# A decoder layer on eight cores: most of the weights' low parts made by VectorE, and four stages in a new order

**Profile.** One profiled execution on the slowest core, in us unless ns is written; L12 is line 12 of the kernel. 1 busy time (PEld: TensorE's weight loads), 2 busy tenths in 40 slices (PEclk: granted clock), 3 DMA queues, 4 the chain that ended last, 5 costly groups with the idle time before them and its releaser, 6 DMA issues.

```text
span 1476.5 us, 22484 instructions; the slowest of 8 cores (1466.6 to 1476.5 us)
## 1 busy us (share of the span) xinstructions
PE 1372.6 (93%) x9201; PEld 1318.4 (89%) x9201; DVE 768.0 (52%) x1123; ACT 591.0 (40%) x843; POOL 688.9 (47%) x310
## 2 busy tenths in 40 slices
PE   6999999999989899898999999999699997889887
PEld 6999999999989899898998888999588887889887
DVE  3232322235955829567213226766635574757775
ACT  5334332235424334243224116453444553454443
POOL 3545555573646556374343333335322123536662
PEclk9999999999999999999999999999899998789999
DMA  7544444423534435243642322231121113636662
GB/s 207 169 137 129 122 130 121 120 72 110 145 100 117 129 102 143 86 139 106 173 143 63 100 86 72 67 106 58 43 72 58 44 32 107 221 99 223 216 217 74
DMA packets 51998, 171.80 MB, mean 116 GB/s; under 512 B 7860, under 2 KB 10548, under 8 KB 51896
## 3 DMA queue, kind: packets, MB, share of 16 engines
q1 hardware_dynamic: 46528, 158.82, 35.6%
q0 software_dynamic: 2304, 8.39, 1.8%
q10 hardware_dynamic: 3064, 3.16, 1.0%
HBM read 167.92 MB, written 2.42 MB: 115 GB/s over the span
## 4 chain that ended last, share of the span: by engine, by line
PE 76%; DVE 13%; issue 5%; ACT 3%; POOL 2%; DMA 1%; SPq 0%; DVEq 0%; ACTq 0%
PE ps L441 32%; PE ps L758 9%; PE ps L454 7%; PE ps L564 6%; PE ps L456 3%; PE ps L900 3%; PE ps L1565 2%; DVE taps L983 2%; POOL wl L401 2%; PE ps L1384 1%; PE ps L1852 1%; PE ps L1556 1%; DVE eb L1693 1%; DMA raw<-in_w_tiles 1%; ACT wh L396 1%
## 5 line engine op out<-in xcount | busy, mean ns | idle before, releaser
L401 POOL TENSOR_TENSOR wl<-raw,wh 128x1024 fp32r<-128x1024 f32 x227 | 560.6, 2485 | 616.5 <-ACT wh L396 616.2
L396 ACT CAST wh<-raw 128x1024 fp32r<-128x1024 f32 x238 | 244.8, 1045 | 289.8 <-PE ps L758 115.9
L441 PE MATMUL ps<-xb,wh 128*128 128x320 f32 x1408 | 266.1, 310 | 0.0
L441 PEld LDWEIGHTS ps<-xb,wh 128*128 128x128 f32 x1408 | 220.4, 188 | 4.7 <-issue 4.0
L441 PE MATMUL ps<-xa,wh 128*128 128x388 f32 x800 | 206.8, 340 | 0.0
L441 PE MATMUL ps<-xb,wl 128*128 128x320 f32 x704 | 160.4, 309 | 0.0
L441 PEld LDWEIGHTS ps<-xa,wh 128*128 128x128 f32 x800 | 146.0, 188 | 0.0
L983 DVE SCALAR_TENSOR_TENSOR taps<-glu,wdw,taps 128x162 f32<-128x162 f32 x224 | 146.0, 722 | 0.0
L441 PE MATMUL ps<-xa,wl 128*128 128x388 f32 x400 | 136.0, 340 | 0.0
L833 DVE TENSOR_TENSOR acc_b<-acc_b,ps 128x640 f32<-128x640 f32 x80 | 65.7, 821 | 118.2 <-PE ps L758 118.2
L441 PEld LDWEIGHTS ps<-xb,wl 128*128 128x128 f32 x704 | 117.9, 188 | 0.0
(11 more groups left out here) (293 smaller groups left out, 2970.9 us busy)
## 6 DMA issues: line engine op xcount, KB each, us to landing
raw<-in_w_tiles SPq DMA_DIRECT2D x262, 512.0 KB, 3.9
raw_more<-in_w_tiles SPq DMA_DIRECT2D x32, 512.0 KB, 4.7
acc_b<-in_xb_t SPq DMA_DIRECT2D x8, 320.0 KB, 4.2
acc_a<-in_xa_t SPq DMA_DIRECT2D x8, 194.0 KB, 7.9
x_scratch<-cy ACTq DMA_DIRECT2D x1, 528.0 KB, 2.7
out_k_t<-ka ACTq DMA_DIRECT2D x1, 528.0 KB, 9.3
x1o<-x_scratch ACTq DMA_DIRECT2D x1, 528.0 KB, 6.1
out_y_t<-x1o ACTq DMA_DIRECT2D x2, 264.0 KB, 2.1
```

What stands on the lines that cost most here:

```text
L396: act.copy(high(n), raw_tile(n)).then_inc(S["w_high"], 1)
L401: eng.tensor_tensor(low(n), raw_tile(n), high(n).bitcast(F32), ALU.subtract) \
L441: mm = pe.matmul(out, w(n, kb * P, (kb + 1) * P), x[:, part, kb, cols], start=(kb == 0 and k == 0), stop=(kb == KB - 1 and k == 2))
```

**Timings so far.**

- median of three timed runs: 1480.38 us (1477.95 to 1480.58)
- the profiled execution: 1478.25 us
- its slowest core's span: 1476.5 us
- spans of the other cores: 1466.6 to 1474.0 us
- low parts on GpSimd, all: 259
- low parts on VectorE, all: 35

**Reference program.**

```python
x <- LN1(alpha*x + 0.5*SwiGLU_1(x))
h = x @ w_in                       # q | k | v | conv_in | gates
beta[t,s] = sigmoid(q_t.k_s/sqrt(d) + b_sb[h])
A[t,s] = beta[t,s] * prod_{s<j<t} (1 - beta[t,j])
B = conv module(conv_in)           # GLU -> causal depthwise conv w=31 -> LN -> swish -> pointwise
mix = (sigmoid(g_a) * (A @ w_proj_a) + sigmoid(g_b) * B) @ w_out
x <- LN2(alpha*x + mix)
x <- LN3(alpha*x + 0.5*SwiGLU_2(x))
```

**Modification.**

**Who makes the low parts.** A function `low_by` takes the place of the list. VectorE makes those of the near projections' slots except the two tiles of each down projection and the tile behind them (17 of 20 in a period of four slots), those of the first three far key tiles and the first value tile, and all from the last two pb tiles (`PB_LATE` = 6) on. That is 159 of 294, and 12 tiles of the far attention stay with GpSimd, as all of the near attention and the first feed-forward but the first three tiles do. VectorE comes up to a tile with `lows_dve`, as GpSimd does with `lows_to`.

```diff
-LOW_BY = ["dve" if n < 3 or n >= RING_GROWS + 2 and n % 5 in (1, 3) else "pool" for n in range(W_END)]
+def low_by(n):
+
+    if n < 3 or PLACE["kb", 0] <= n <= PLACE["kb", 1] + 2 or n >= PLACE["pb", PB_LATE]:
+        return "dve"
+    if CONV_FIRST <= n < CONV_END:
+        return "pool" if STREAM[n][0] == "db" or STREAM[n - 1][0] == "db" else "dve"
+    return "pool"
...
+        def lows_dve(dve, end):
+
+            for n in range(dve_lows[0], min(end, W_END)):
+                if LOW_BY[n] == "dve":
+                    low_part(dve, n)
+            dve_lows[0] = max(dve_lows[0], end)
```

```diff
+        def conv_odd_dve(dve, s):
...
+            prodb_dve(dve, j)
+            lows_dve(dve, n + 5)
+            take(dve, i, 2)
+            lob_dve(dve, j)
+            lows_dve(dve, n + 6)
+            take(dve, i, 3)
+            lows_dve(dve, n + 7)
+            take(dve, i, 4)
+            lows_dve(dve, n + 8)
+            if s % 4 == 3:
+                for k in range(TAPS_EVEN, TAPS_EVEN + TAPS_ODD):
+                    tap(dve, i, k)
+                addb_dve(dve, s // 4)
+                lows_dve(dve, n + 10)
+                last_taps(dve, i, TAPS_EVEN + TAPS_ODD)
```

```diff
             for kb in range(KB):
                 pe.wait_ge(S["b_x1_lo"], kb + 1)
                 keys(0, (0, 1), kb)
-                if kb == 3:
-                    var(1)
-            tile_ready(pe, PLACE["kb", 2])
-            for kb in range(KB):
-                keys(0, (2,), kb)
-            pe.wait_ge(S["pb_sum"], KB)
+                if 2 <= kb < 6:
+                    var(1, (2 * kb - 4, 2 * kb - 3))
             for kb in range(KB):
                 pe.wait_ge(S["b_x1_lo"], KB + kb + 1)
-                keys(1, (0, 1, 2), kb)
+                keys(1, (0, 1), kb)
...
+            for kb in range(KB):
+                high_x(0, (kb,))
+                squares(1, (kb,))
```

```diff
-SCORE_AT = (0, 2, 3, 5, 7, 9, 10, 12, 14, 15, 17, 18, 20, 21, 23, 24)
-TURN_AT = (4, 5, 7, 9, 11, 12, 14, 16, 17, 19, 20, 22, 23, 25, 26, 28)
-PAIR_AT = (6, 10, 14, 17, 25, 26, 30, 30)
+SCORE_AT = (0, 2, 4, 5, 7, 9, 11, 12, 14, 15, 18, 20, 21, 23, 24, 26)
+TURN_AT = (4, 6, 7, 9, 11, 13, 14, 16, 17, 20, 22, 23, 25, 26, 28, 29)
+PAIR_AT = (8, 10, 17, 18, 28, 29, 32, 32)
...
+                if t == len(STEPS) - 1:
+                    lo_part(dve, ax, cy, 2, slice(0, KB - 2))
+            for m in (KB - 2, KB - 1):
+                add_pair(m)
+            lows_dve(dve, W_PA + 1)
+            lo_part(dve, ax, cy, 3, slice(KB - 2, KB))
+            lows_dve(dve, W_PA + 2)
+            pb_dve(dve, PB_LATE)
+            pb_dve(dve, PB_LATE + 1)
+            lows_dve(dve, W_PA + 3)
```

```diff
                 both_halves(dve, hbuf[:, j % 2, :], 2 * (j % 2), NQ).then_inc(S["g_sum"], 1)
+                n = W_FF2 + KB + 3 * j - 3
+                lows_dve(dve, n + 1)
...
                 both_halves(dve, h, 2 * (j % 2) + 1, NQ).then_inc(S["u_sum"], 1)
+                lows_dve(dve, n + 2)
...
+                lows_dve(dve, n + 3)
                 dve.wait_ge(S["h_hi"], j + 1)
                 dve.tensor_tensor(hx[:, j % 3, 1, :], h, hx[:, j % 3, 0, :].bitcast(F32), ALU.subtract) \
                     .then_inc(S["h_lo"], 1)
-                for n in range(3 * j - 4, 3 * j - 1):
-                    if n >= 0:
-                        low_dve(dve, W_FF2 + KB + n)
```

More of the change, by code:

```diff
@@ L95, in stream @@
         tiles += [("db", 2 * g), ("db", 2 * g + 1)]
[L96 removed]
+    tiles += [("pb", t) for t in range(PB_EARLY, PB_LATE)]
     tiles += [("kb", m) for m in range(K_FIRST)]
@@ new lines, in last_taps @@
+        def last_taps(dve, i, first):
+            tap0 = (CW + 2) * i
+            for j in range(first, CW - 1):
+                tap(dve, i, j)
+            dve.wait_ge(S["tap_done"], tap0 + CW - 1)
+            dve.tensor_tensor(taps[:, 0, :], taps[:, 0, :], taps[:, 1, :], ALU.add).then_inc(S["tap_done"], 1)
+            if i == 0:
+                dve.wait_ge(S["x1_saved"], 16)
+            j = CW - 1
+            dve.wait_ge(S["tap_done"], tap0 + CW)
+            for dst, lo, n in ((cy[:, i, 0:P], 0, P), (cy[:, i, P:NQ], GP, DQ)):
+                dve.scalar_tensor_tensor(out=dst, in0=glu[:, j + lo:j + lo + n], scalar=wdw[:, i, j:j + 1],
+                                         in1=taps[:, 0, lo:lo + n], op0=ALU.mult, op1=ALU.add) \
+                    .then_inc(S["tap_done"], 1)
```

358 lines of the change are left out of this document (194 added, 164 removed).

**Effect.** New time over old: 0.940, so faster.

The changed kernel takes 0.940 of the time before, 95% interval 0.938 to 0.9425. The profiled one took 1391.04 us (span 1388.9), which is 87.2 under the profiled execution before; the prediction said 90.3 less, 1388.

The account below looks back on a forecast made before the run. TensorE was taken as the bound, its waits and low clock as what could be won. Terms 38 + 3.8 + 16.9 + 9.7 + 5.9 + 16 = 90.3 off 1478.25 gave 1388 us, range 1374 to 1416 (about 0.8).

Parts of the forecast that it names:

- Price of a low part on VectorE: All stages: a low part takes VectorE 1.22 us against GpSimd's 2.40, with 3.41 kept as upper bound.
- Rival C: Feed-forward and projections: low parts on VectorE cost more than 1.22 us, up to 3.41; about 1580 us; chance 0.05.
- Convolution, -38: Four convolution periods: TensorE's waits and clock loss go, 9.5 us each, as taps fall to 0.31 us.
- Gap, -23.9: Last down projection to far attention: far attention starts 23.9 us earlier; -16.9 net of one key tile moved behind.
- now both key tiles are made low by VectorE: Gap: both low parts made at about 1039 and 1042, before the normalisation finishes, so keys start with its first block.
- Far attention, -9.7: Far stage: 9.7 us of TensorE's 15.6 us idle time and clock loss go; bounds 2 and 15.
- the prediction's sign of being wrong: Far attention: the prediction is wrong if this stage, with 12 low parts on GpSimd, keeps its waits.
- Projections, -5.9: End of far stage to second feed-forward: 66.7 us becomes 60.8, two moved pb tiles included; bounds +8 to -12.
- Second feed-forward, -16: Second feed-forward: VectorE's cycle of 6.0 to 6.1 us matches TensorE's 6.04; 156.7 us becomes 140.7; bounds +2 to -21.
- near attention: Near attention: two pb tiles of 1.88 us leave for the end of the far stage, -3.8 us there.
- A: Tail: VectorE saturated, a cycle of 7.1 us gives the old feed-forward time, total 1410 us; chance 0.14.
- B: Convolution: the new order leaves a wait, half of each 9.5 us stays, total 1407 us; chance 0.12.

Follow-up runs that it names:

- e1: Changed kernel, but GpSimd makes all low parts of the convolution's slots again, the new order kept: 1402.1 us, ratio 0.947 to the kernel before.
- e3: Changed kernel, but eight taps of each odd convolution slot stand ahead of its first low part and take again: 1402.2 us, ratio 0.947.
- e5: Changed kernel, but GpSimd makes the convolution's low parts and eight taps of each odd slot stand ahead of the takes: ratio 0.959, convolution 354.6 us.
- e2: Changed kernel, plus useless GpSimd subtractions beside VectorE's low parts in the convolution: 1449.7 us, ratio 0.978.
- e7: Changed kernel, but GpSimd makes the low parts of the first three far key tiles and first value tile: ratio 0.941, gap 36.8 us.
- e4: Changed kernel, but VectorE also makes the far attention's 12 low parts: 1397.3 us, ratio 0.9425, far stage 146.0 us.
- e6: Changed kernel, but from the last two pb tiles on GpSimd makes three of five low parts again, the new order kept: 1422.1 us, ratio 0.9615.
- e10: Changed kernel, plus one unused VectorE subtraction in each of the second feed-forward's 22 blocks: ratio 0.956, that stage 151.4 us.
- e8: Changed kernel with all its new orders, but every low part made by the engine that made it before the change: 1422.6 us, ratio 0.962.
- e11: Changed kernel, but GpSimd makes the third low part of each second feed-forward block: ratio 0.950, that stage 145.7 us.

**Why the prediction came out, point by point.**

*Price of a low part on VectorE.* 1.22, measured 1.22 (median 1222 ns of 101; no one of them over 1228). Rival C fell with it.

*Convolution, -38, measured -36.0.* What was to be seen came: no wait, 81.6 us a period, clock 1.00, taps of 0.31 where GpSimd rests. The reason given was half right. The prediction made the gain hang on the low parts' move ("the taps' excess goes with GpSimd's work"); e1 shows that the takes' new place alone gives it with the taps still slow, e3 that the move alone gives it with the old place, e5 that one is needed. The warning beside it, that with taps of 1.39 us the convolution would be VectorE's (78 us of taps in a period), took the slowest group for all: the 224 taps took 146.0 us before the change, 0.65 each, and 120.5 in e1, where VectorE was busy for only 59.9 us of a period of 82.15. Even in e2 the taps were 35.0 us of the 95.3. That TensorE does come to wait for VectorE when it has low parts and held taps is what e2 shows.

*Gap, -23.9 for the start of the far attention, measured -20.8.* The step "now both key tiles are made low by VectorE" names the wrong cause: e7 has them from GpSimd in time, and ScalarE's rows show why. The sizes: keys after 12.9 us, not 11.7, mainly because one multiplication of `sig_b` met the last GpSimd low part and took 2.00 us, not 0.30 (the prediction had allowed up to one microsecond); and from keys to the second half 13.0, not 10.8, because its variances were spread to the sixth key block and rstd waited for the last of them (ScalarE stood 3.10 us for it). With 0.3 won behind that, 1.2 + 2.2 - 0.3 are the 3.1 us.

*Far attention, -9.7 net of the key tile, measured -5.6.* This and the feed-forward are the largest misses. "About two thirds" of idle time and clock loss was a choice between 2 and 15, not a sum, and of GpSimd's low parts it looked at the last alone. The wait of 4.80 us went as forecast, but the prediction's sign of being wrong, that the far stage keeps its waits, came in part (5.4 of 8.2 us). A pair of GpSimd low parts in the middle, at 1105.6, still held a chain: e4 gets 3.6 us by removing the twelve, all of it around that pair (28.3 us and not 31.9 for the same work), and 5.6 + 3.6 = 9.2 would have been the term.

*Projections, -5.9, measured -7.4.* VectorE is the bound there as said: its rows stand without a gap from 1196 to 1213, and what follows a low part starts 1.14 us after it. The prediction's terms (51, 2.4 and 6.8) add up to 60.2 us, not to the 60.8 that it wrote; 59.5 was measured. e6 gives the 7.4 back (68.0). Of the new order's parts here, the operand made ahead and the four PSUM banks, none was tried alone.

*Second feed-forward, -16, measured -20.2.* Mechanism and cycle were right (5.9 against 6.0 to 6.1 forecast, pieces 6.03 apart). The term that was too large is what I added for a paced start and low clock: 22 x 6.03 = 132.7, and the stage needed 4.5 more, not 8.

*The sum.* Four terms were too large (far 4.1 us, gap 3.1, convolution 2.0, near attention 0.6), two too small (feed-forward 4.2, projections 1.5), and 1.3 came ahead of the first mark. So 9.8 us stand against 7.0, and most of the agreement of 1388 with 1391 is errors that cancel, which is luck. Of the rivals, A's condition was nearly met (e10), B's was not, and none of the prediction's cases separated the orders from the engine: e8 shows the orders worth 56 us and the engine's change 32, nearly all in the tail.

**What to carry to other kernels.**

A change that moves work to another engine and also reorders it is two changes: price each alone, stage by stage, for here the order carried the convolution and the gap, and the engine the tail. Ahead of a short operation that others wait for, put nothing that a neighbour can hold; what can be held goes behind it, where it costs nothing. A VectorE whose cycle is 98% of TensorE's does no harm, while one low part in three given to GpSimd (e11) cost 8.5 us.
